# Encoder block on one core: who issues the loads of W2 in the expert loop

## What was changed

ScalarE, which so far only computes in the loop, issues the two loads of W2. It waits for the same counts of `s_used` as SyncE did. The first part is issued after the block's sigmoids, the second after the last of the block's three evictions. ScalarE's loop runs one block fewer and reads the next expert's number at its start; the last block stands behind the loop, without loads. SyncE's loop keeps b1 and W1.

```diff
         with sp.Fori(0, pairs) as i:
             for q in range(2):
...
                     sp.wait_ge(s_used, 2 * USES * i + (USES * q + k + 1))
                     load_w1(q, k, e2)
-                for f in range(2):
-                    sp.wait_ge(s_used, 2 * USES * i + (USES * q + NK // 2 + f + 1))
-                    load_w2(f, e1)
...
-        for f in range(2):
-            sp.wait_ge(s_used, 2 * USES * pairs + (NK // 2 + f + 1))
-            load_w2(f, e1)
...
+        def gated(g, r):
+            if r < 2:
+                act.wait_ge(s_yf, g + 1)
+            else:
+                act.wait_ge(s_used, USES * g + USES)
+            act.activation(YN[:, r, :], bank[3 + r // 2][:, 256 * (r % 2):256 * (r % 2 + 1)], ACT.Copy,
+                           scale=GTC[:, r:r + 1]).then_inc(s_yn, 1)
+
+        def load_w2(f, e):
+            act.dma_start(W2[:, 4 * f:4 * f + 4, :],
+                          w2[bass.ds(e, 1), :, :].rearrange("e (p f) n -> (e p) f n", f=NF)[:, 4 * f:4 * f + 4, :]
+                          ).then_inc(s_w2[f], 16)
+
+        with act.Fori(0, last) as g:
+            following = act.value_load(EMAP[0:1, bass.ds(g + 1, 1)], min_val=0, max_val=E - 1)
+            sigmoids(g)
+
+
+            act.wait_ge(s_used, USES * g + (NK // 2 + 1))
+            load_w2(0, following)
+
+
             act.wait_ge(s_gc, g + 1)
             for r in range(NG):
...
+                gated(g, r)
+            load_w2(1, following)
+        sigmoids(last)
+        act.wait_ge(s_gc, 2 * pairs + 2)
+        for r in range(NG):
+            gated(last, r)
```

More of the change, by code:

```diff
@@ L449, in load_w1 @@
                          ).then_inc(s_w1[q][k], 16)
[L451 to L454, removed]
         with sp.Fori(0, pairs) as i:
@@ L1127, in _, with sigmoids @@
         act.wait_ge(s_emap, 1)
-        blocks = act.value_load(EMAP[0:1, N_BLOCKS:N_BLOCKS + 1], min_val=E, max_val=E + 2 * HALF)
-        with act.Fori(0, blocks) as g:
+        pairs = act.value_load(EMAP[0:1, N_PAIRS:N_PAIRS + 1], min_val=E // 2 - 1, max_val=E // 2 - 1 + HALF)
+        last = 2 * pairs + 1
+        def sigmoids(g):
             for r in range(NG):
```

## The program it belongs to

```python
def expert_block(args):
    xb, e = args                       # tokens of one expert, its number
    hh = xb @ w1[e] + b1[e]            # 1024 -> 2048
    x_glu = jnp.minimum(hh[..., ::2], SWIGLU_LIMIT)
    x_lin = jnp.clip(hh[..., 1::2], -SWIGLU_LIMIT, SWIGLU_LIMIT)
    act = x_glu * jax.nn.sigmoid(SWIGLU_ALPHA * x_glu) * (x_lin + 1.0)
    return act @ w2[e] + b2[e]         # 1024 -> 1024
y = lax.map(expert_block, (xin, block_e)).reshape(P, D)
out = jnp.zeros((T, D), jnp.float32).at[buf_tok].add(y.astype(jnp.float32) * buf_gate[:, None])
```

## The kernel as it stood

| what | value |
|---|---|
| median of the runs | 1462.59 us |
| profiled execution, its own time | 1465.17 us |
| its span, first to last instruction | 1463.3 us |
| TensorE matmul busy | 1396.5 us (95%) |
| ScalarE busy | 215.1 us (15%) |
| VectorE busy | 478.1 us (33%) |
| mean granted TensorE clock | 0.981 of full speed |
| DMA over the span | 453.51 MB, mean 310 GB/s |

### One profiled run, no edit

How to read it: one execution, slowest core, us unless ns; L and a number is a source line. 1 busy time by engine, 2 the same in 40 slices (tenths; PEclk the granted TensorE clock), 3 DMA queues, 4 the chain that set the end, 5 groups by cost and what they waited for, 6 DMA issues and landing times.

```text
span 1463.3 us, 32356 instructions
## 1 busy us (share of the span) xinstructions
PE 1396.5 (95%) x13689; PEld 757.7 (52%) x13689; DVE 478.1 (33%) x1122; ACT 215.1 (15%) x449; POOL 356.6 (24%) x484
## 2 busy tenths in 40 slices
PE   6999989898989999999999999999999999999993
PEld 3444445555345556556554554555665554544551
DVE  2052453335322233322222333222223332222233
ACT  2052243423000000001000000000000000000002
POOL 1000000033442222233322222333222223322222
PEclk9999999999799999999999999999999999999997
DMA  8310000663669999999999999999999999999833
GB/s 309 108 58 16 11 26 0 212 290 138 265 272 405 401 401 391 405 401 410 405 405 404 408 397 409 410 408 403 403 406 399 397 407 407 411 403 407 330 136 122
DMA packets 62125, 453.51 MB, mean 310 GB/s; under 512 B 15279, under 2 KB 24255, under 8 KB 37524
## 3 DMA queue, kind: packets, MB, share of 16 engines
q1 hardware_dynamic: 39956, 428.11, 71.2%
q0 software_dynamic: 20256, 19.17, 5.8%
q10 hardware_dynamic: 1888, 5.88, 1.1%
HBM read 443.32 MB, written 18.94 MB: 316 GB/s over the span
## 4 chain that ended last, share of the span: by engine, by line
PE 87%; DVE 7%; issue 3%; ACT 1%; DMA 1%; POOL 0%; DVEq 0%; ACTq 0%; POOLq 0%
PE bank L801 42%; PE bank L808 22%; PE bank L531 6%; PE bank L524 6%; PE bank L694 4%; DVE mem L1508 1%; PE bank L622 1%; PE bank L573 1%; DVE mem L1512 1%; PE bank L794 1%; DVE mem L1516 1%; ACT mem L960 1%; PE bank L661 1%; DVE mem L1510 1%; PE bank L668 1%
## 5 line engine op out<-in xcount | busy, mean ns | idle before, releaser
L801 PE MATMUL bank<-mem 128*32 128x512 f32 x6144 | 686.7, 593 | 5.3 <-issue 4.6
L801 PEld LDWEIGHTS bank<-mem 128*32 128x32 f32 x6144 | 343.7, 110 | 326.0 <-issue 195.3
L808 PE MATMUL bank<-mem 128*32 128x256 f32 x6144 | 388.5, 380 | 9.8 <-DVE mem L1518 2.6
L808 PEld LDWEIGHTS bank<-mem 128*32 128x32 f32 x6144 | 239.3, 110 | 154.8 <-issue 43.5
L1508 DVE TENSOR_TENSOR mem<-bank,mem 128x512 f32<-128x512 f32 x96 | 63.6, 663 | 694.1 <-PE bank L801 694.1
L947 POOL DMA_INDIRECT sum_d<-mem x96 | 152.9, 1593 | 17.1 <-issue 16.9
L1132 ACT ACTIVATE mem<-mem 128x256 f32<-128x256 f32 x96 | 44.2, 460 | 678.8 <-DVE mem L1509 678.8
L936 POOL COPY mem<-mem 128x3 f32 x32 | 6.2, 194 | 484.1 <-DMA sum_d<-mem 477.3
L908 POOL DMA_INDIRECT mem<-hn_d,mem x102 | 106.4, 1043 | 32.5 <-issue 32.4
L524 PE MATMUL bank<-mem 128*128 128x512 f32 x192 | 85.0, 603 | 1.5 <-ACT mem L985 1.5
L531 PE MATMUL bank<-mem 128*128 128x512 f32 x192 | 85.6, 599 | 0.0
(11 more groups left out here) (197 smaller groups left out, 682.9 us busy)
## 6 DMA issues: line engine op xcount, KB each, us to landing
mem<-in_w SPq DMA_DIRECT2D x192, 2048.0 KB, 9.9
mem<-in_w_in SPq DMA_DIRECT2D x6, 2048.0 KB, 13.4
mem<-in_w_out SPq DMA_DIRECT2D x1, 4096.0 KB, 15.1
mem<-rel_d ACTq DMA_DIRECT2D x8, 448.0 KB, 5.6
mem<-in_x SPq DMA_DIRECT2D x4, 512.0 KB, 5.8
hn_d<-mem POOLq DMA_DIRECT2D x4, 512.0 KB, 6.6
sum_d<-mem ACTq DMA_DIRECT2D x1, 2048.0 KB
mem<-sum_d SPq DMA_DIRECT2D x4, 512.0 KB, 5.2
```

Of the source, the lines that this page charges most:

```text
L801: m = pe.matmul(bank[r][GR * j:GR * (j + 1), :], XT[:, r, k, :], W1[q][:, k, 512 * j:512 * (j + 1)], start=k == 0, stop=k == NK - 1)
L808: m = pe.matmul(bank[3 + r // 2][GR * j:GR * (j + 1), 256 * (r % 2):256 * (r % 2 + 1)], ATT[:, r, 2 * f2 + c, :], W2[:, 2 * f2 + c, 256 * ...
```

## Expected

The prediction took TensorE to bound the expert loop, with W2's halves about 15 us early and b1's earlier issue waited for by nobody. The sum on the path was zero, so 1462.5 us, range 1457 to 1470.

## Timing with the edit

Slower: a run takes 0.83% more time than it did.

With the change the kernel takes 1474.99 us (median of 8 runs, 1473.99 to 1478.1), where the kernel before takes 1463.31 us in the same comparison. The ratio is 1.0083, with a 95% interval of 1.0072 to 1.0094: about 12 us slower, outside the range of the prediction. The profiled execution took 1476.76 us; its span is 1474.9 us against 1463.3.

A forecast was written before the change was run, and what follows sets the result against it.

The forecast's parts named there:

- TensorE sets the time in the expert loop: Expert loop: TensorE's two lines run 686.7 and 388.5 us, 1,075 us together, with only 5.3 and 9.8 us idle before them.
- no load of weights is waited for: Expert loop: nothing shows TensorE waiting for weights; both W2 halves land about 15 us early.
- W2's issue by ScalarE is free by itself: ScalarE's loop: two more issues, 0.59 us for a one-descriptor SyncE issue; nothing to do for some 16 us after the second half.
- SyncE may ask for b1 some 7 us sooner: SyncE's queue, freed of W2: b1 can be asked for about 7 us sooner, which nobody waits for.
- the sum on the path is therefore zero: Expert loop: moving W2's two issues adds nothing on the path, so 1462.5 us, no change.
- idle 9.8 us: Idle time just before one of TensorE's two expert-loop lines, 9.8 us, most of it not caused by a load.
- a lower DMA rate from two queues: Weight loads: alternating W2 and W1 packets cost 4% (405 to 390 GB/s), giving about 1486 us; no separate chance given.
- a time slower by over 0.2%: Whole kernel: the slower outcome, chance 0.19, against 0.69 within and 0.12 faster by over 0.2%.

The follow-up runs named there:

- SyncE held back: The change, all W2 on ScalarE, but SyncE's b1 issue and register loads wait for ScalarE's last eviction, against the kernel before: ratio 1.0016 (1.0006 to 1.0026).
- the first comparison: The change as it stands, first measured against the kernel before: 1474.99 us against 1463.31, ratio 1.0083.
- the second: The change as it stands, measured again against the kernel before, beside follow-up runs: 1465.31 us against 1456.86, ratio 1.0058.

## Afterwards

### Why the prediction was wrong

The prediction said 1462.5 us and no change; the kernel took 1474.99 us, 0.83% more than before.

- **That TensorE sets the time in the expert loop, and that no load of weights is waited for, was right.** In the loop after the change no wait of TensorE ends with a load of weights: a 2 MB load still lands 10.1 to 11.0 us after its issue, some 15 us early.
- **That W2's issue by ScalarE is free by itself was right for the first part.** With only the first part of W2 moved to ScalarE and the second left on SyncE, the ratio to the kernel before is 0.9996 (0.9986 to 1.0007).
- **The step that failed is the sentence that SyncE may ask for b1 some 7 us sooner, which nobody waits for, and that the sum on the path is therefore zero.** It looked only at who waits for b1 (the 8 KB bias of the hidden product), not at what else runs when b1 is issued. Freed of W2, SyncE issues b1 in the middle of TensorE's product with W2: in the block that was read 0.18 us ahead of GpSimd's first gather, where it used to go out 7.6 us behind it. The main cause of the loss is this shift. Beside the gathers the feeding of TensorE already breaks off late in each product; with b1's issue there too, these breaks grow, and the product goes from 12.45 to 12.77 us, 10.2 us over 32 products of the 11.6 us between the two profiles. With b1 and the register loads held until the last eviction, and all of W2 still on ScalarE, the ratio to the kernel before fell from 1.0058 to 1.0016, so 6 of 8.5 us went. With only the first part of W2 on ScalarE and b1 early, the ratio was 1.0056 again. With the register load moved out of the way the cost stayed (1.0070), so of the two it is b1's issue. With the gathers of the changed kernel moved out of the product, the products in which b1 still went out early took 10.89 us and the others 10.82. So the cost in the product needs b1's early issue and the gathers together, and ScalarE's issue of W2's first part is beside them in every run that shows the cost: with all of W2 on SyncE, b1 early cost only 0.17%.
- **The reading of "idle 9.8 us" hid a larger loss.** The prediction took the idle time before the matmuls of the product with W2 as all that TensorE lost there. In the kernel before, matmul spans overlap, so the page counted TensorE as busy, while the weight loads of the product with W2 stood idle for 43.5 us without a shown wait. Most of it belongs to the gathers: with the gathers moved behind the additions the late breaks vanish, 13.1 us of that idle time are left, and the kernel before becomes 28 us faster (0.9810).
- **The rival that the prediction named, a lower DMA rate from two queues, did not happen.** The rate from 800 to 900 us was 398 GB/s against 405, but as no wait of TensorE for weights appears, that is taken as the lower demand of a slower loop and not as a limit. The prediction gave 0.19 to a time slower by over 0.2%, which came, but not by this way.

Open: where b1 was early and SyncE also issued W2, b1 went out 0.14 us behind the first gather instead of 0.18 us ahead of it; whether this moment or ScalarE's issue beside it matters was not separated. Nor was b1's issue separated from its transfer. By what path an issue of SyncE and the gathers of GpSimd stop TensorE's feeding is in no row. The 2.5 us left with SyncE held back have no place in its trace, whose span was 1456.8 us. Nor is it known why the change cost 12 us in the first comparison and 8.5 in the second.

### What to carry to other kernels

Before a change frees a queue's engine, list what that engine will issue sooner and what runs at that moment: here an 8 KB load per expert that nobody waits for made up most of the change's cost, beside another engine's indirect transfers. Look at TensorE's weight loads (their idle time that "issue" ended) and at the length of a whole product, not only at its matmuls' busy time, whose overlapping spans hide breaks in its feeding. A transfer that is wanted later can be tried in another stretch: in the kernel before, moving the gathers out of the product with W2 into the next hidden product gave 1.9%. What they then meet has to be read again: with the same move TensorE waited 15.2 us for gathered rows in the changed kernel, and 6.6 us for loads of W2 in the kernel before, where it had waited for neither.

### What the runs showed of the hardware

- While GpSimd issues gathers, TensorE's weight loads come in bursts: about six, then a gap of 0.55 to 0.59 us. In the product of 128x256 matmuls the first gap begins 2.4 to 3.0 us after the first gather in the blocks that were read; in the hidden product, whose matmuls have 512 columns, the additions to DRAM leave no such gaps between matmuls. With the gathers moved out of the product there was not one such gap late in 32 products.
- A denser row of indirect transfers does stop the hidden product, in the kernel before too. In the loop's first block GpSimd issues 16 indirect writes in a row, from 389.95 to 410.29 us, about 1 us each. The first hidden product takes 35.9 us there from its first matmul's start to its last one's, the other 31 take 20.4 to 20.6 us; its matmuls stand still for up to 0.82 us at a time and wait for nothing that the profile shows. That is about 15 us per execution, and no run tried to win it back:

```profile
403.56 1.04 PE L801 MATMUL bank<-mem 128*32 128x512 f32 x2 [0.79 <-issue]
404.98 2.02 PE L801 MATMUL bank<-mem 128*32 128x512 f32 x4 [0.38 <-issue]
407.82 1.03 PE L801 MATMUL bank<-mem 128*32 128x512 f32 x2 [0.82 <-issue]
408.02 0.98 POOL L924 DMA_INDIRECT tab_d<-mem  x1 [0.30 <-issue]
```

- SyncE's register load took 0.64 us as a median right behind b1's issue in the changed kernel, beside the gathers, and 0.65 us right behind it in the kernel before, where the gathers are over by then; without b1's issue just ahead it took 0.28 us in both. So the longer time goes with the issue ahead of it and not with the gathers.
- The granted clock was 1.00, the upper level of 2.4 GHz, from 500 to 1300 us, before and after, so the loss isn't the clock's.
